# Router products with the weights stationary, and squares summed on TensorE

### What is the reference?

```python
x = (x + g1 * y).astype(x.dtype)                        # y: output projection of attention
h = rms_norm(x, norm_g[i, 1]) * (1.0 + sc2) + sh2
...
grp_logits = (h @ w_grp + b_grp).astype(f32)            # 4 groups
grp = jnp.argmax(grp_logits, axis=-1)
...
exp_logits = (h @ w_exp + b_exp).astype(f32).reshape(T, MOE_GROUPS, MOE_PER_GROUP)   # 32 experts
in_grp = jnp.take_along_axis(exp_logits, grp[:, None, None], axis=1)[:, 0]
p_in, top_i = lax.top_k(jax.nn.softmax(in_grp, axis=-1), MOE_TOPK)                   # 2 of them
```

### What does the change do?

The router product is turned round. Before, a block of xT (128 features x 128 tokens) was the stationary operand and the 36 router columns moved, once for each half of the tokens, so that the logits came out with tokens on the partitions. Now the router weights (64 columns, 36 of them in use) are stationary and the 256 tokens of the block move, into PSUM partitions 0 to 63 of a bank of its own. The squares of every block are summed by TensorE at once, with a stationary of 32 columns of ones, into partitions 64 to 95 of the same bank; the five additions on VectorE are gone, and a square's buffer is free again when TensorE has summed the block. Behind the last block VectorE copies the 96 x 256 result to SBUF, and TensorE transposes it in two halves into the bank `logits`, from which the square root and the logits are read as before. The transposes of xT come behind that.

```diff
--- before.py
+++ after.py
@@ -116,6 +116,7 @@
         for i in range(2):
             plan.use(("out", u, i))
     plan.use(("out", 1, 2))
+    plan.use(("router", 0), fills=0)
     plan.use(("logits",))
     plan.turn = 0
     transposes(1)
@@ -302,7 +303,7 @@
         g1n, g2n = vec[:, 112:120], vec[:, 120:128]
         wrp = vec[:, 128:640].rearrange("p (k n) -> p k n", k=KD)
         pm16, em8 = vec[:, 680:696], vec[:, 696:704]
-        sq_sum = vec[:, 720:976]
+        lgT = vec[0:96, 720:976]
         shift_w = vec[:, 980:1268].rearrange("p (k n) -> p k n", k=KD)
         shift_p = vec[:, 1268:1304]
         expert_cols, rs2 = ccol, rs[:, 0, :]
@@ -385,8 +386,8 @@
             "x_squared", "x_root", "x_scaled", "h_high", "h_rest"))
         bias_s, wrp_s, spread_s, perm_s = (sem(n) for n in (
             "shift_summed", "router_scaled", "columns_spread", "expert_columns"))
-        x2_s, sq2_s, root2_s, rs2_s, sq_sum_s = (sem(n) for n in (
-            "x2_ready", "x2_squared", "x2_root", "x2_rs", "x2_squares_added"))
+        x2_s, sq2_s, ss2_s, root2_s, rs2_s = (sem(n) for n in (
+            "x2_ready", "x2_squared", "x2_summed", "x2_root", "x2_rs"))
 
 
         oh_s = sem("att_o_high")
@@ -935,11 +936,11 @@
                 if c == 2:
                     early_high(15)
                 await_x2(act, c)
-                if c >= 3:
-                    act.wait_ge(sq_sum_s, c - 2)
-                a.activation(sq2[:, c % 2, :] if c else sq_sum, xT[:, c, :], ACT.Square).then_inc(sq2_s, 1)
+                if c >= 2:
+                    act.wait_ge(ss2_s, c - 1)
+                a.activation(sq2[:, c % 2, :], xT[:, c, :], ACT.Square).then_inc(sq2_s, 1)
             b = await_full(act, ("logits",))
-            a.activation(rs2, b[:, 0:80].rearrange("p (t n) -> p t n", t=NT)[:, :, 36], ACT.Sqrt, scale=1.0 / D,
+            a.activation(rs2, b[:, 0:192].rearrange("p (t n) -> p t n", t=NT)[:, :, 64], ACT.Sqrt, scale=1.0 / D,
                          bias=eps[:, 0:1]).then_inc(root2_s, 1)
             a.preload_act_table_set("exp_and_others")
 
@@ -1328,13 +1329,6 @@
                     b = bank(("o", n))
                     dve.wait_ge(oh_s, n + 1)
                     emptied(v.tensor_tensor(oTl[:, n, :], b[:, 0:T], oTh[:, n, :].bitcast(FP32), ALU.subtract), ("o", n))
-            def add_square(c):
-
-                dve.wait_ge(sq2_s, c + 1)
-                if c > 1:
-                    dve.wait_ge(sq_sum_s, c - 1)
-                v.tensor_tensor(sq_sum, sq_sum, sq2[:, c % 2, :], ALU.add).then_inc(sq_sum_s, 1)
-
             early_rest(14)
             router_columns()
             for u in range(2):
@@ -1352,16 +1346,13 @@
                             ins.then_inc(x2_s, 1)
                         else:
                             emptied(ins, ("out", u, i))
-                        if c == 6:
-                            add_square(4)
-                            add_square(5)
                     if u == 0 and i == 1:
                         early_rest(15)
-                        add_square(1)
                         router_bias()
-                    if u == 1 and i == 0:
-                        add_square(2)
-                        add_square(3)
+            dve.wait_ge(ss2_s, KD)
+            b = bank(("router", 0))
+            emptied(v.tensor_copy(lgT, b[0:96, 0:T]), ("router", 0))
+
 
             def rt(at, *shape):
                 size = 1
@@ -1394,7 +1385,7 @@
             dve.wait_ge(rs2_s, 1)
             b = bank(("logits",))
             for tt in range(NT):
-                ins = v.scalar_tensor_tensor(logit[:, tt, :], b[:, 40 * tt:40 * tt + 36], rs2[:, tt:tt + 1], rbias,
+                ins = v.scalar_tensor_tensor(logit[:, tt, :], b[:, 96 * tt:96 * tt + 36], rs2[:, tt:tt + 1], rbias,
                                              ALU.mult, ALU.add)
             emptied(ins, ("logits",))
             await_copied(dve, ("logits",))
@@ -1991,23 +1982,18 @@
                     ada_col(ADA_ORDER.index(ADA_AT[p - 1]))
             for p in range(KD):
                 await_copied(pe, ("o", p))
-            logits = bank(("logits",))
+            router = bank(("router", 0))
 
             def route_product(c):
 
                 if c == 0:
                     pe.wait_ge(wrp_s, 1)
-                    open_bank(pe, ("logits",))
+                    open_bank(pe, ("router", 0))
                 await_x2(pe, c)
-                for tt in range(NT):
-                    t.matmul(logits[:, 40 * tt:40 * tt + 36], xT[:, c, P * tt:P * tt + P], wrp[:, c, 0:36],
-                             start=(c == 0 and tt == 0), stop=(c == KD - 1), skip_group_check=True)
-
-            def sum_squares(of, final=False):
-
-                for tt in range(NT):
-                    last = t.matmul(logits[:, 40 * tt + 36:40 * tt + 37], of[:, P * tt:P * tt + P], ones[:, 0:1],
-                                    start=False, stop=final, skip_group_check=True)
+                t.matmul(router[0:64, 0:T], wrp[:, c, :], xT[:, c, :], start=(c == 0), stop=(c == KD - 1))
+                pe.wait_ge(sq2_s, c + 1)
+                last = t.matmul(router[64:96, 0:T], ones[:, 0:CAP], sq2[:, c % 2, :], start=(c == 0), stop=(c == KD - 1))
+                last.then_inc(ss2_s, 1)
                 return last
 
             for n in range(3):
@@ -2029,19 +2015,17 @@
                 for k in range(KD):
                     if f == 1 and k == 4:
                         route_product(6)
-                        pe.wait_ge(sq_sum_s, 5)
-                        sum_squares(sq_sum)
                     c = slice(P * f, P * f + P)
                     last = product(b[:, 0:T], (uh[:, k, c], ul[:, k, c]), (oTh[:, k, :], oTl[:, k, :]), k == 0, k == KD - 1)
                 filled(last, ("out", 1, 1 + f))
                 if f == 0:
                     route_product(4)
                     route_product(5)
-            pe.wait_ge(sq2_s, 7)
-            sum_squares(sq2[:, 0, :])
             route_product(7)
-            pe.wait_ge(sq2_s, 8)
-            filled(sum_squares(sq2[:, 1, :], final=True), ("logits",))
+            b = open_bank(pe, ("logits",))
+            await_copied(pe, ("router", 0))
+            t.transpose(b[:, 0:96], lgT[:, 0:P], ident[0:96, 0:96])
+            filled(t.transpose(b[:, 96:192], lgT[:, P:T], ident[0:96, 0:96]), ("logits",))
             for tt in range(NT):
                 for half in range(2):
                     b = open_bank(pe, ("T", 1, tt, half))
@@ -2066,8 +2050,7 @@
             t.matmul(b[:, 64:96], ones, chosen[:, 0, :], start=True, stop=False)
             last = t.matmul(b[:, 64:96], ones, chosen[:, 1, :], start=False, stop=True)
             filled(last, ("router", 1))
-            await_copied(pe, ("logits",))
-            keep_busy(bank(("logits",)), 6)
+            keep_busy(bank(("router", 0)), 6)
             for name in [("T", 1, tt, i) for tt in range(NT) for i in range(2)]:
                 await_copied(pe, name)
 
```

### What does the profiler show before the change?

How to read it: one execution, slowest core, us unless ns; L and a number is a source line. 1 busy time by engine, 2 the same in 40 slices (tenths; PEclk the granted TensorE clock), 3 DMA queues, 4 the chain that set the end, 5 groups by cost and what they waited for, 6 DMA issues and landing times.

```text
span 1289.7 us, 16431 instructions
## 1 busy us (share of the span) xinstructions
PE 1085.1 (84%) x7212; PEld 822.8 (64%) x7212; DVE 508.8 (39%) x594; ACT 399.4 (31%) x464; POOL 39.8 (3%) x69
## 2 busy tenths in 40 slices
PE   6999999556557474666699999999999999999997
PEld 4995593212213131313199998889888788999985
DVE  3544641110201010101165545448644885554543
ACT  2435641000000000000154443346535444344332
POOL 1001200000000000000000000000000310000000
PEclk9999999787788796878799999999999999999999
DMA  9897988999999999999956544535454344655520
GB/s 366 302 352 286 363 313 359 429 426 429 427 427 429 427 427 429 426 423 421 365 167 196 184 174 177 211 128 196 146 183 176 120 173 134 199 193 196 196 98 33
DMA packets 110465, 358.16 MB, mean 278 GB/s; under 512 B 8356, under 2 KB 56120, under 8 KB 95032
## 3 DMA queue, kind: packets, MB, share of 16 engines
q1 hardware_dynamic: 108472, 352.59, 70.8%
q10 hardware_dynamic: 1920, 4.49, 1.0%
HBM read 356.01 MB, written 1.05 MB: 277 GB/s over the span
## 4 chain that ended last, share of the span: by engine, by line
PE 73%; DMA 17%; DVE 5%; ACT 2%; issue 2%; SPq 1%; POOL 0%; DVEq 0%; ACTq 0%
PE psum L1853 17%; PE psum L1855 17%; PE psum L1854 17%; DMA spare<-in_moe_w_down_dram 9%; DMA ring<-in_moe_w_down_dram 7%; PE psum L2159 4%; PE psum L2130 3%; PE psum L2080 3%; PE psum L2166 2%; PE psum L2119 2%; DMA ring<-in_sb_w_in_dram 2%; DVE x L1472 1%; PE psum L2148 1%; PE psum L1800 1%; PE psum L1897 1%
## 5 line engine op out<-in xcount | busy, mean ns | idle before, releaser
L1500 DVE TENSOR_TENSOR wl<-ring,wh 128x2048 fp32r<-128x2048 f32 x102 | 234.3, 2302 | 244.3 <-ACT wh L1012 242.8
L1012 ACT ACTIVATE wh<-ring 128x2048 fp32r<-128x2048 f32 x102 | 195.2, 1916 | 322.4 <-PE psum L1855 303.8
L1853 PE MATMUL psum<-hTh,wh 128*128 128x256 f32 x832 | 235.2, 283 | 0.7 <-issue 0.7
L1854 PE MATMUL psum<-hTl,wh 128*128 128x256 f32 x832 | 234.9, 282 | 0.0
L1855 PE MATMUL psum<-hTh,wl 128*128 128x256 f32 x832 | 234.7, 282 | 0.0
L1853 PEld LDWEIGHTS psum<-hTh,wh 128*128 128x128 f32 x832 | 158.7, 191 | 0.9 <-issue 0.9
L1855 PEld LDWEIGHTS psum<-hTh,wl 128*128 128x128 f32 x832 | 158.7, 191 | 0.0
L1854 PEld LDWEIGHTS psum<-hTl,wh 128*128 128x128 f32 x832 | 158.6, 191 | 0.0
L2130 PE MATMUL psum<-ring,m_xT 128*32 128x512 f32 x448 | 98.1, 664 | 49.9 <-DMA spare<-in_moe_w_up_dram 41.2
L2130 PEld LDWEIGHTS psum<-ring,m_xT 128*32 128x32 f32 x448 | 24.8, 121 | 105.5 <-issue 105.5
L1853 PE MATMUL psum<-wh,hTh 128*128 128x512 f32 x224 | 89.4, 399 | 3.1 <-DVE wl L1500 1.7
(11 more groups left out here) (330 smaller groups left out, 1593.0 us busy)
## 6 DMA issues: line engine op xcount, KB each, us to landing
ring<-in_ffn_w_in_dram SPq DMA_DIRECT2D x44, 1024.0 KB, 7.7
ring<-in_moe_w_down_dram SPq DMA_DIRECT2D x16, 2048.0 KB, 32.0
ring<-in_w_mix_in_dram SPq DMA_DIRECT2D x32, 1024.0 KB, 6.2
ring<-in_moe_w_gate_dram SPq DMA_DIRECT2D x15, 2048.0 KB, 28.7
ring<-in_moe_w_up_dram SPq DMA_DIRECT2D x13, 2048.0 KB, 30.3
ring<-in_ada_w_dram SPq DMA_DIRECT2D x24, 1024.0 KB, 12.6
spare<-in_moe_w_up_dram SPq DMA_DIRECT2D x11, 2048.0 KB, 32.4
ring<-in_ffn_w_out_dram SPq DMA_DIRECT2D x20, 1024.0 KB, 6.5
```

Source lines behind the costliest of these rows:

```text
L1012: a.activation(dst, src, ACT.Copy).then_inc(split_h, 1)
L1500: v.tensor_tensor(split_half(h, wl), raw_half(h), split_half(h, wh).bitcast(FP32), ALU.subtract)\
L1853: t.matmul(dst, sh, mh, start=first, stop=False, skip_group_check=True)
L1854: t.matmul(dst, sh, ml, start=False, stop=False, skip_group_check=True)
```

### How fast was the old version?

| | |
|---|---|
| median of 3 runs | 1289.79 us (1288.65 to 1291.42) |
| the profiled execution | 1291.42 us |
| its span | 1289.7 us |
| PE, DVE, ACT, POOL busy | 84%, 39%, 31%, 3% of the span |
| DMA queue q1 | 352.59 MB, 70.8% of 16 engines' span |

### Faster or slower?

New time over old: 1.0054, so slower.

The changed kernel takes 1295.94 us (median of 5 runs, 1294.6 to 1297.63) against 1289.79 us before (5 runs, 1288.15 to 1291.42): a ratio of 1.0054, 95% interval 1.004 to 1.0068. It is slower by some 6 us. Over all ten recorded executions of the changed kernel, the profiled one (1298.7 us) among them, the median is 1296.4 us and the highest time 1300.03 us. The span of the profiled execution is 1297.0 us against 1289.7 us.

The account below looks back on a forecast made before the run. TensorE was taken to set the pace in the router stage, and behind it the DMA stream of expert weights. No change for the blocks and +0.9 us for the tail became about +1.0 us: 1290.8 us, within 1288.8 to 1293.8 us.

Parts of the forecast that it names:

- Where TensorE's time reaches the end: Router stage ahead of the first expert matmul: time lost or gained there should reach the end nearly one for one.
- The tail behind the last block: Between last sum and square root: a PSUM copy (0.42 us), two transposes (0.38 us together) and semaphores add about +0.9 us.
- Dropping VectorE's additions: Router stage: the dropped additions lay beside waits for TensorE and give nothing back.
- The overlap of product and sum: First seven router blocks: product and sum overlap at 0.49 us a block, 3.4 us against 3.6 before, about no change.
- The counter case: Router blocks: without overlap 6.4 us, +2.8 us, with the tail +3.7 us, 1293.5 us; slower overall had chance 0.25.
- The sum: Whole change: blocks and tail together 0 to +1.1 us, about +1.0 us, giving 1290.8 us.

### Why was the prediction wrong?

**The main cause.** The change makes the kernel 6.15 us slower mainly because the router product (64 columns of TensorE's array wide) and the sum of squares (32 columns wide) do not run side by side on TensorE, although they use different columns: their tiles, the parts of the array that they occupy, differ in width. Two blocks took 2.25 us in the changed kernel, against 0.81 to 0.89 us for the products of two blocks before. With the sum made 64 columns wide and nothing else changed, two blocks took 1.02 us and the kernel 1292.04 us instead of 1295.94 us: some 4 of the 6 us are this one effect (3.9 us by the medians; the stage on the chain got 4.36 us shorter).

**Where TensorE's time reaches the end: right.** The prediction read from the DMA share (0.32 from 197 to 203 us, then 1.01 up to 630 us) that the stream of expert weights waits for the first expert matmul, so that a delay ahead of it arrives at the end nearly one for one. From the first router product to the first gather of the experts the changed kernel took 6.19 us longer, and its median is 6.15 us higher. The stretch behind, up to the last matmuls that combine the experts' outputs, took 442.96 us before and 443.77 us after.

**The tail behind the last block: right in size, with one term left out.** It was put at +0.9 us for a copy out of PSUM and two transposes ahead of the transposes of xT. From the last block's addition to the first of those transposes it took 1.46 us before and 2.53 us after, +1.07 us. The copy was 0.43 us, where another copy of the same width had given 0.42 us, and together with the two transposes and the waits it made 0.94 us. The rest, some 0.15 us, is the last block's own product and sum, for which the prediction had put nothing.

**Dropping VectorE's additions: right.** They were said to give nothing back. In the kernel before, the chain from the first router product to the last block's addition holds TensorE's work alone and no addition of squares. The last block's product begins 0.55 us behind the last projection matmul before and 0.57 us in the changed kernel. With the additions put back and the three sums of before, the kernel took 1292.74 us, less than the changed one; that run also does five sums fewer, so it shows only that the additions cost less than those sums.

**The overlap of product and sum: wrong, and the step that failed.** The prediction took 0.49 us for a product with its sum, from two matmuls in the attention that write different halves of the array, and so 7 x 0.49 = 3.4 us for the first seven blocks, no change against before. These blocks took 3 x 2.25 + 1.12 = 7.87 us. (For the same blocks before the change it allowed 3.6 us at most, and they took 3.31 us, a small miss that adds to this one.) The row it relied on was of two matmuls with tiles of the same width, 128*64 and 128*64; the change puts 128*64 beside 128*32. Awaiting the square ahead of the product left 2.25 us as it was, so the semaphore between the two is not the reason; equal widths removed it. With equal widths the price of the prediction was good: 1.02 us for two blocks, 0.51 us each.

The Trainium skill has this as a rule: its page "TensorEngine Tiling (Array Packing)", section "Key Properties", says "Mode switching requires drain: Changing tiling mode (not just tile) drains the TensorE", and its section "Available Configurations" lists 128×64 and 128×32 as different configurations. These traces agree: 2.25 us with mixed widths, 1.02 us with equal ones. By that rule product and sum would not have been counted on to overlap.

**The counter case: right in kind, too small.** The strongest way to "slower" was named, no overlap, but priced at 0.46 us for each matmul and 1293.5 us, and made the less likely one. Its reason (the wait for the square, the alternation of product and sum) was the wrong one as well: the wait moved ahead of the product changed nothing, and with equal widths the same wait and the same order overlapped. One f32 matmul streams 256 columns in 0.43 us (records 0.21 us apart, two to a matmul), and each change of width adds 0.13 us: four matmuls with four changes took 2.25 us; with the two products first and then the two sums, two changes fewer, 1.99 us. In the load timeline of the changed kernel the weight loader is idle for 0.39 to 0.41 us ahead of a load of another width, and the load begins together with its matmul (both at 168.76 us); with equal widths it ran some 0.2 us ahead of it (167.19 and 167.41 us). Fourteen matmuls at 0.56 us are 7.8 us, and not 6.4 us.

**The sum.** It was 0 for the blocks and +0.9 for the tail, put together as about +1.0 us (for the last 0.1 us it names no term). Measured between starts on TensorE: +4.24 us for three pairs, +0.32 us for block 6, +0.34 us for the four entries from full-width matmuls into the router's (0.21 us instead of 0.12 us from start to start, and 0.52 instead of 0.45 us for the first), +1.07 us for the tail, +0.14 us behind it, 6.11 us together. In the kernel with equal widths the last three terms are still there, the tail with 0.97 us, its three pairs cost 0.53 us more than before (1.01 to 1.02 us each), and its block 6 costs 0.22 us less: together 1.76 us, and it stayed 1.83 us longer in the stage.

**The range** ended at 1293.8 us, just above the 1293.5 us of the counter case, which had no price for the change of width.

### What carries over to other kernels?

Before counting on two small matmuls to run side by side on TensorE, compare their tile shapes (the `rows*columns` in the rows), not only whether their columns are disjoint: only equal shapes overlapped here, and padding the 32-column stationary to 64 columns, with results that nobody reads, saved 3.9 us here. Where shapes must differ, group the matmuls by shape, for each change cost 0.13 us (two changes fewer in a pair of blocks: 1.99 us instead of 2.25 us). Only 64 beside 32 columns was tried. And a price taken from a row of the trace holds for the new instruction only if everything that decides the overlap is the same in both.

### What did the runs show of the hardware?

- With equal widths (64 columns each) the overlap of two f32 matmuls over all 128 rows is nearly complete: the sum's records begin 0.00 to 0.01 us behind the product's, and four matmuls of 256 columns take 1.02 us.
- With unequal widths (64 and 32) there is none, though the columns are disjoint: 0.56 us for each of four.
- Tiles of 32 columns overlap among themselves: in the attention of the kernel before, eight matmuls of 512 columns on four places took 1.86 us.
- In the load timeline the change of width shows as idle time marked "issue", 0.39 to 0.41 us ahead of the load of another width; the change itself costs 0.13 us of it. The mark names neither semaphore nor engine; the change of shape from row to row, and a load that begins no earlier than its matmul, tell what it is.
